# State transfers moved from the SyncE to the ScalarE DMA queue, a new order of the weight stream, and a later point at which the weight ring grows

**Trace summary.** The page is one execution under the profiler, slowest core; times in us unless marked ns, Lnnn a source line. Parts: engine busy times, 40 slices in busy tenths (PEclk is TensorE's granted clock), DMA queues, the critical chain, the costliest instruction groups (busy, mean ns, idle before and its releaser), DMA issues.

```text
span 754.8 us, 10498 instructions; the slowest of 8 cores (749.2 to 754.8 us)
## 1 busy us (share of the span) xinstructions
PE 668.4 (89%) x3572; PEld 470.7 (62%) x3572; DVE 610.9 (81%) x893; ACT 492.5 (65%) x640; POOL 51.9 (7%) x42
## 2 busy tenths in 40 slices
PE   4899999998889999999797998969999877778775
PEld 4789777776646988677464986555654433333454
DVE  5767777888978889978588529989999988889975
ACT  4584637765766667666555335748979877778672
POOL 0000030022002110000022002100000000000000
PEclk9999999999999999999799999978999999999887
DMA  9998779999999999996999999999999999999990
GB/s 275 338 323 271 249 227 301 335 328 332 323 337 323 320 306 337 332 306 198 312 340 312 297 341 273 322 321 337 335 327 333 342 321 337 326 331 339 325 326 31
DMA packets 63988, 231.89 MB, mean 307 GB/s; under 512 B 7232, under 2 KB 7744, under 8 KB 63808
## 3 DMA queue, kind: packets, MB, share of 16 engines
q1 hardware_dynamic: 63792, 230.89, 93.7%
q10 hardware_dynamic: 144, 0.34, 0.2%
HBM read 226.12 MB, written 5.08 MB: 306 GB/s over the span
## 4 chain that ended last, share of the span: by engine, by line
PE 56%; DMA 18%; DVE 13%; issue 8%; ACT 2%; POOL 2%; SPq 2%; DVEq 0%; POOLq 0%; ACTq 0%
PE product L905 13%; PE product L896 13%; DMA w_raw<-w 9%; DVE w_lo L551 8%; DMA w_raw_weighted<-w 5%; PE keys L1012 4%; PE keys L943 4%; DMA w_raw_rows<-w 4%; PE keys L944 4%; PE keys L949 4%; PE turned L970 2%; POOL rstd L404 2%; PE product L1032 2%; ACT w_hi L432 2%; PE turned L963 1%
## 5 line engine op out<-in xcount | busy, mean ns | idle before, releaser
L551 DVE TENSOR_TENSOR w_lo<-w_raw,w_hi 128x1024 fp32r<-128x1024 f32 x287 | 339.4, 1219 | 59.1 <-ACT w_hi L432 58.7
L432 ACT CAST w_hi<-w_raw 128x1024 fp32r<-128x1024 f32 x287 | 290.5, 1050 | 76.5 <-DMA w_raw<-w 30.6
L905 PE MATMUL product<-w_lo,x_own_split 128*84 128x512 f32 x448 | 149.8, 416 | 25.7 <-DVE w_lo L551 24.8
L896 PE MATMUL product<-w_hi,x_own_split 128*84 128x512 f32 x448 | 147.8, 412 | 2.1 <-DVE x_own_split L770 1.6
L905 PEld LDWEIGHTS product<-w_lo,x_own_split 128*84 128x84 f32 x448 | 60.2, 154 | 96.1 <-DVE w_lo L551 77.7
L432 ACT CAST w_hi<-w_raw_rows 128x1024 fp32r<-128x1024 f32 x70 | 71.8, 1047 | 40.7 <-DMA w_raw_rows<-w 19.8
L551 DVE TENSOR_TENSOR w_lo<-w_raw_rows,w_hi 128x1024 fp32r<-128x1024 f32 x70 | 83.3, 1220 | 16.8 <-ACT w_hi L432 8.9
L896 PEld LDWEIGHTS product<-w_hi,x_own_split 128*84 128x84 f32 x448 | 65.7, 155 | 34.5 <-issue 6.4
L943 PE MATMUL keys<-x_keys_hi,w_hi 128*128 128x280 f32 x256 | 69.3, 299 | 11.2 <-ACT w_hi L432 9.7
L404 POOL TENSOR_TENSOR rstd<-var_eps,minus_half 42x1 f32<-42x1 f32 (+1 forms) x10 | 34.2, 3416 | 552.4 <-DVE var_eps L668 282.3
L944 PE MATMUL keys<-x_keys_lo,w_hi 128*128 128x280 f32 x256 | 68.2, 295 | 0.0
(11 more groups left out here) (131 smaller groups left out, 758.7 us busy)
## 6 DMA issues: line engine op xcount, KB each, us to landing
w_raw<-w SPq DMA_DIRECT2D x287, 512.0 KB, 9.0
w_raw_rows<-w SPq DMA_DIRECT2D x70, 512.0 KB, 18.5
w_raw_weighted<-w SPq DMA_DIRECT2D x48, 512.0 KB, 19.0
w_raw_rotated<-w SPq DMA_DIRECT2D x11, 512.0 KB, 18.9
state<-s_in SPq DMA_DIRECT2D x8, 512.0 KB, 6.7
s_out<-state SPq DMA_DIRECT2D x8, 512.0 KB, 11.8
x_keys_raw<-xk SPq DMA_DIRECT2D x4, 560.0 KB, 10.2
constants<-consts SPq DMA_DIRECT2D x1, 1159.5 KB, 16.9
```

The lines of the kernel that those rows point to most:

```text
L432: act.copy(w_hi[:, q % SPL, :], w_raw(q)).then_inc(w_h, 1)
L551: TT(w_lo[:, q % SPL, :], w_raw(q), f(w_hi[:, q % SPL, :]), ALU.subtract).then_inc(w_l, 1)
L896: x = mm(out, rows_of(k0 + k), wh[:, k, :], start=(k0 + k == 0), stop=False)
L905: x = mm(out, rows_of(k0 + k), wl[:, k, :], start=False, stop=(k0 + k == KPC * GROUP_CHUNKS[kind] - 1))
```

**Starting point.**

| what | value |
|---|---|
| time, median of 3 runs | 761.06 us (757.7 to 773.49) |
| the profiled execution's own time | 756.96 us |
| its span, slowest core | 754.8 us (cores 749.2 to 754.8) |
| busy PE, DVE, ACT | 668.4 us (89%), 610.9 us (81%), 492.5 us (65%) |
| moved by DMA | 231.89 MB, mean 307 GB/s, 93.7% of 16 engines' span on SyncE's queue |
| weight parts, SyncE's issue to landing (median) | 9.0 us (`w_raw`), 18.5 us (`w_raw_rows`) |
| state load and store, issue to landing (median) | 6.7 us and 11.8 us |

**Reference program.**

```python
def retention_layer(h, pos, w_in, w_out, state):          # layer 0, 8 heads, dk 256, dv 512
    proj = h @ w_in
    q, k, v, g = jnp.split(proj, [RET_QK, 2 * RET_QK, 2 * RET_QK + RET_V], axis=-1)
    ...
    q = rotary(q, pos) * jnp.asarray(RET_DK ** -0.5, q.dtype)
    k = rotary(k, pos)
    ...
    yn = ((yf - mu) * lax.rsqrt(var + GN_EPS)).astype(h.dtype)
    return (jax.nn.silu(g) * yn) @ w_out, S_new

def retention_chunk(q, k, v, S):
    ...
    scores = jnp.einsum('bhld,bhmd->bhlm', q, k) * dmask
    out = (jnp.einsum('bhlm,bhmv->bhlv', scores, v)
           + jnp.einsum('bhld,bhdv->bhlv', q, S) * q_decay[:, :, None])
    S_new = S * s_decay[:, None, None] + jnp.einsum('bhmd,bhmv->bhdv', k * k_decay[:, :, None], v)
    return out, S_new

def conv_layer(h, w_in, conv_w, w_out, state):            # layer 1
    b_gate, c_gate, v, z = jnp.split(h @ w_in, 4, axis=-1)
    u = c_gate * v
    ...
    conv = sum(conv_w[j] * up[:, j:j + L] for j in range(CONV_WIDTH))
    return (jax.nn.silu(z) * b_gate * conv) @ w_out, new_state

xp = layer_norm(alpha * xp + mp, ln_g[i], ln_b[i])        # after each layer, both groups
```

**Patch.** The state loads and stores move from SyncE's program to ScalarE's, a store from 10 (in the end 16) chunks behind the end of its V group to 5. `ROUND_ORDER` has a new order. The ring gains the place of the x rows five chunks behind the last `w` group, not three; this is part 192 of the stream, where it was part 188.

```diff
 ROUND_ORDER = (
-    "KKQKQKQQQKKQsKQKQGGsGGwGwGwGGwGwGwGwGw",
-    "VKVVVVVVVGGGGQKQQQOOKOOVVVVVVVVOOKOOK",
-    "OOsOKOQQKQQOKOGGsGGOOwGwGwGwGGwGwGwGwVVVVVVVV",
-    "GGGGOOOOVVVVVVVVOOOOOOOOOOOO",
+    "KKQKQQKQQKKQsQKKQGGsGGGwGwGwGwGwGwGwGwVVKVVVVVVGGGGQQQQOOKOOKVVVVVVVVOOKOOKOKOsKQQQQOOKOOOOsGGGwGwGGwGwGwGGwGwGwVVVVVVVVGGGGOOOOVVVVVVVVOOOOOOOOOOOO",
 )
...
-ROWS_GONE, WEIGHTED_GONE = (PARTS * n_ for n_ in (W_AT[-1] + 3, V_END[-1] + 11))
+ROWS_GONE, WEIGHTED_GONE = (PARTS * n_ for n_ in (W_AT[-1] + 5, V_END[-1] + 11))
...
                 load_chunk(n)
                 if n == 1:
                     sp.dma_start(con[:, :], consts).then_inc(con_in, 16)
-                hd = ended(V_END, n, -5)
-                if hd is not None:
-                    if hd >= 2:
-
-                        sp.wait_ge(s_st[hd % 2], 16 * (hd // 2))
-                    sp.dma_start(state[:, hd % 2, :, :], s_in[hd]).then_inc(s_ld[hd % 2], 16)
-
-                hd = ended(V_END, n, 10 if n - 10 < V_END[-2] else 16)
-                if hd is not None:
-                    sp.wait_ge(s_new, DKB * (hd + 1))
-                    sp.dma_start(s_out[hd], state[:, hd % 2, :, :]).then_inc(s_st[hd % 2], 16)
...
                         act.copy(k_raw[:, hd % PAIR, b, :], k_bank[2 + b][:, 0:NK]).then_inc(k_ev, 1)
+                hd = ended(V_END, n, 5)
+                if hd is not None:
+                    act.wait_ge(s_new, DKB * (hd + 1))
+                    act.dma_start(s_out[hd], state[:, hd % 2, :, :]).then_inc(s_st[hd % 2], 16)
+                hd = ended(V_END, n, -5)
+                if hd is not None:
+                    if hd >= 2:
+
+                        act.wait_ge(s_st[hd % 2], 16 * (hd // 2))
+                    act.dma_start(state[:, hd % 2, :, :], s_in[hd]).then_inc(s_ld[hd % 2], 16)
```

**Estimate beforehand.** The prediction took DMA transfers at 332 GB/s to set the end, so only DMA idle time removed earlier counts. Border 5, states 2 and order 3 us sum to 10 us, from about 758 to 748 us, range 737 to 760.

**Outcome.** Faster: a run takes 0.84% less time than it did.

With the whole change the kernel takes 753.77 us (median of 20 runs, 749.86 to 777.0), beside 759.78 us before (20 runs, 757.37 to 794.32). The ratio of the undisturbed executions (the next paragraph says which these are) is 0.9916, with a 95% interval of 0.9897 to 0.9935: some 6.4 us, or 0.8%, faster.

The account below looks back on a forecast made before the run.

Parts of the forecast that it names:

- The bytes set the end, and the change is worth the DMA idle time that it removes: From 500 to 720 us DMA engines are always busy at 332 GB/s; only idle time removed before that counts.
- The border gives 5 us: At 340 to 360 us, some 6.8 us DMA idle; four more parts, 6.3 us of transfers, take back 5 us.
- The states on the other queue give 2 us: Two state loads hold SyncE 26.0 us, mostly covered by queued transfers (share 0.96 at 400 to 420 us); moving gives 2 us.
- The new order gives 3 us by TensorE's idle time at 80 to 100 us: In the 80 to 120 us hole, only TensorE's own 3.1 us idle at 80 to 100 can be won: 3 us.
- The sum, 10 us: Gains from three DMA holes added, 5 + 2 + 3 us, taking about 758 us to 748 us.
- ScalarE's casts are held by the new waits: State and store waits before ScalarE's casts, half as long as SyncE's 26.0 us, with gains lost: about 770 us.

**Why the prediction was right in its mechanism and where it was wrong.**

The main cause of the gain is the border of the ring. With nothing changed but the point at which the ring takes the place of the x rows (part 192 of the stream instead of 188), four executions with every core at a mean clock above 0.94 took 750.4 to 752.2 us, where twelve such of the kernel before took 757.0 to 762.8 us on the same chips, and the mean span of pairs of cores with a mean clock above 0.94 fell from 752.2 to 745.6 us, by 6.6 us. The whole change moved the time by 6.4 us.

- **The bytes set the end, and the change is worth the DMA idle time that it removes.** Held. From 500 to 720 us the DMA engines are full at 332 GB/s before and after. Their idle time, summed over 60 to 140 and 240 to 470 us and taken as a mean over cores, fell from 24.7 to 17.2 us, by 7.4 us (before rounding), and the time by 6.4 us. With parts of the change the two also went the same way, to within 2 us: with the moved states alone the idle time rose by 1.3 us and the span by 1.0 us, with the new order alone they fell by 3.0 and 2.3 us.
- **The border gives 5 us.** Right in its mechanism, a little too small. SyncE comes to the end of the last weighted group at the same time as before (on the mean 354.2 and 355.2 us, 354.9 before), but with four more parts of 512 KB asked for; at 332 GB/s these are 6.3 us. The idle time at 310 to 365 us fell from 8.5 to 0.3 and 1.2 us in the two profiles of the border alone, a little more than these four parts, which stays open, and the span by 6.6 us.
- **The states on the other queue give 2 us.** Wrong. Alone they gave nothing (753.3 us beside 752.3, inside its uncertainty). The step that failed is the one from idle time removed in one stretch to time won at the end: 1.2 us went away at 365 to 430 us, and 2.1 us came back at 430 to 470 us, where TensorE is busy throughout (40.00 of 40 us on the slowest core) and SyncE waits only for raw buffers to come free. That the lead was lost because the ring was full fits this, but is argued and not shown. Moving the states also let the last weighted group end later, by 2 us alone (357.0 beside 354.9 us) and by 3 us with border and order (355.8 beside 352.6 us). In all profiles with moved states TensorE's granted clock at 220 to 240 us was lower, 0.80 to 0.85 on the mean of the cores beside 0.93 to 0.98 in all others; what brings that about is open. The transfer rate did not change while both queues carried data: at 365 to 430 us it was 326 GB/s at a share of 1.00 with the states alone moved, and 323 GB/s at 0.98 before (means over the cores). With this agrees what the Trainium skill says in "DMA: Bandwidth & Descriptors", section "Issuing engines are not separate DMA queues": transfers of all issuing engines run on the same 16 DMA engines, and another issuer saves only the time that it takes to issue them.
- **The new order gives 3 us by TensorE's idle time at 80 to 100 us.** Near in size, by luck: wrong in place, and not to be added. TensorE's busy time there is 16.91 us before and 16.93 us after, the DMA share 0.73 in both. Alone the order saved 2.3 us. It brought the end of the last weighted group forward by some 2 us (354.9 to 352.7 us), and so it shortened the hole that the border closes as well. Most of these 2 us fit TensorE's clock: at 310 to 320 us its mean granted clock was 0.82 in the old order, behind a pause of 1.2 us in front of the scores of the second pair of heads, and 1.00 in the new one, where the longest pause is 0.6 us. With the border, the order added only some 0.8 us (745.6 to 744.8 us, less than its uncertainty).
- **The sum, 10 us.** Too large, since the terms were added as if each took another hole, and one of them was zero: 6.4 us measured. The measured 753.77 us lie inside the stated 737 to 760. That the sum missed by no more than 4 us is in part luck, as the border was put 1.6 us too low and the other two terms together some 4 us too high.
- **ScalarE's casts are held by the new waits.** The strongest way to the other side did not come about: on core 7 after the change, ScalarE's casts waited for a new state once, for 1.0 us, and the profile shows no wait of theirs for a store.

Border and order without the moved states took 744.8 us per pair of cores at a mean clock above 0.94, the whole change 746.6 us (0.9 and 0.7 us to either side). Together with the later end of the last weighted group this is a hint that the moved states cost the whole change a microsecond or two, and no more than a hint, as it is not known that the two ran on one chip.

**What to carry to other kernels.**

When transfers set the end, look for the moments at which the issuing queue stands before a buffer that isn't free yet, and let it first ask for what can still go into buffers that are: here, one integer in one line, 5 for 3, was worth as much as the whole change. A wait of the issuing queue costs only what the DMA engines are idle (here, 26.0 us of waits for stores went with 1.5 us of idle time), and taking it away brings nothing if the idle time comes back in a later stretch, as it did here. Gains that come out of the same hole don't add up, so count by holes, and not by edits.

**What the runs showed of the hardware that was not expected.**

Moving the state transfers changed how long single transfers take, though not the total rate. From the issue to the landing, in the median, on core 7 after the change:

```profile
state<-s_in ACTq DMA_DIRECT2D x8, 512.0 KB, 8.5
s_out<-state ACTq DMA_DIRECT2D x8, 512.0 KB, 7.8
```

With the same order and border, but the state transfers on SyncE's queue (and a store 10 or 16 chunks behind its V group, not 5), a store took 12.8 us and a load 9.2 us in the mean of the cores' medians; on ScalarE's queue it was 7.8 and 8.5 us. Between the kernel before and the one with the states alone moved, a store went from 12.3 to 8.0 us, but a load from 6.8 to 8.3 us. So the store became quicker by 4 to 5 us in both comparisons, and the load has no one direction. At 365 to 430 us the two queues can be seen beside each other (medians of cores 0, 4, 6 and 7): before, a store took 13.5 to 15.4 us, about as long as a weight part in the same queue (13.3 to 16.1 us); with the states alone moved a store took 7.4 to 8.4 us while a weight part took 20.3 to 20.8 us. So a store on the other queue was not held up by the weight parts on SyncE's; the share of its new place in the program was not measured apart.
